# Laying the three matrices of an expert behind one another and fetching two of them as one transfer

**Profile.** One profiled execution on the slowest core, in us unless ns is written; L12 is line 12 of the kernel. 1 busy time (PEld: TensorE's weight loads), 2 busy tenths in 40 slices (PEclk: granted clock), 3 DMA queues, 4 the chain that ended last, 5 costly groups with the idle time before them and its releaser, 6 DMA issues.

```text
span 1494.6 us, 23102 instructions
## 1 busy us (share of the span) xinstructions
PE 1394.5 (93%) x8472; PEld 1152.7 (77%) x8472; DVE 1085.8 (73%) x1526; ACT 857.6 (57%) x1028; POOL 390.8 (26%) x282
## 2 busy tenths in 40 slices
PE   5999899999999999998999679999999999999983
PEld 4788788888877788787888568888888877777771
DVE  4766776444558677773666778999998888888876
ACT  5644353334456555553444447777777777777764
POOL 2000111111143000000222234665543333333431
PEclk9999999999999999999999879999999999999996
DMA  8344431222131110114666559999999999999987
GB/s 279 103 159 143 145 106 53 107 81 82 65 95 48 57 58 29 29 57 136 218 246 231 198 176 356 391 388 393 393 393 389 381 369 374 374 379 377 375 283 291
DMA packets 63242, 329.12 MB, mean 220 GB/s; under 512 B 11862, under 2 KB 18406, under 8 KB 50882
## 3 DMA queue, kind: packets, MB, share of 16 engines
q1 hardware_dynamic: 45906, 278.60, 49.0%
q0 software_dynamic: 17264, 49.56, 10.9%
HBM read 285.06 MB, written 51.80 MB: 225 GB/s over the span
## 4 chain that ended last, share of the span: by engine, by line
PE 32%; DMA 13%; issue 3%; DVE 3%; ACT 3%; SPq 0%; POOLq 0%; POOL 0%; DVEq 0%; ACTq 0%
PE acc L96 10%; PE acc L98 9%; PE acc L97 9%; DMA plain<-in_w_gate 8%; DMA odd_gate<-in_w_gate 3%; ACT shared L1871 2%; PE acc L2497 1%; PE acc L2527 1%; PE acc L2075 1%; DMA s_h_rows<-plain 1%; DVE split L1876 1%; PE acc L2086 1%; DVE plain L2662 0%; DVE plain L2700 0%; DMA plain<-s_h_rows,plain 0%
## 5 line engine op out<-in xcount | busy, mean ns | idle before, releaser
L96 PE MATMUL acc<-shared,split 128*128 128x512 f32 x936 | 376.1, 402 | 6.8 <-DVE split L1876 3.5
L98 PE MATMUL acc<-shared,split 128*128 128x512 f32 x936 | 367.6, 393 | 0.0
L1876 DVE TENSOR_TENSOR even_lo<-plain,shared 128x4096 fp32r<-128x4096 f32 x48 | 211.7, 4420 | 7.0 <-ACT shared L1871 5.9
L96 PEld LDWEIGHTS acc<-shared,split 128*128 128x128 f32 x936 | 177.7, 190 | 43.7 <-DVE split L1876 3.7
L96 PE MATMUL pa<-shared,a_xT_hi 128*128 128x512 f32 (+1 forms) x480 | 193.6, 403 | 16.5 <-DVE a_w_lo L737 14.2
L98 PEld LDWEIGHTS acc<-shared,split 128*128 128x128 f32 x936 | 176.9, 189 | 38.2
L1871 ACT CAST shared<-plain 128x4096 fp32r<-128x4096 f32 x48 | 174.3, 3634 | 36.3 <-DMA plain<-in_w_up 13.9
L98 PE MATMUL pa<-shared,a_xT_lo 128*128 128x512 f32 (+1 forms) x480 | 186.9, 389 | 0.0
L97 PE MATMUL acc<-even_lo,split 128*128 128x512 f32 x384 | 150.6, 392 | 0.0
L1876 DVE TENSOR_TENSOR split<-odd_rest,shared 128x4096 fp32r<-128x4096 f32 x31 | 137.1, 4422 | 6.1 <-ACT shared L1871 5.8
L2392 POOL DMA_INDIRECT plain<-s_h_rows,plain x32 | 133.1, 4158 | 21.9 <-issue 12.4
(11 more groups left out here) (352 smaller groups left out, 2741.2 us busy)
## 6 DMA issues: line engine op xcount, KB each, us to landing
plain<-in_w_gate SPq DMA_DIRECT2D x16, 2048.0 KB
plain<-in_w_up SPq DMA_DIRECT2D x16, 2048.0 KB
plain<-in_w_down SPq DMA_DIRECT2D x16, 2048.0 KB
odd_rest<-in_w_down SPq DMA_DIRECT2D x16, 2048.0 KB
odd_gate<-in_w_gate SPq DMA_DIRECT2D x16, 2048.0 KB, 19.8
odd_rest<-in_w_up SPq DMA_DIRECT2D x16, 2048.0 KB, 20.7
a_x_turned<-in_x_turned SPq DMA_DIRECT2D x24, 512.0 KB, 3.5
a_x_row<-in_x SPq DMA_DIRECT2D x12, 512.0 KB, 5.0
```

What stands on the lines that cost most here:

```text
L96: pe.matmul(out, st_hi, mv_hi, start=first, stop=False)
L98: return pe.matmul(out, st_lo, mv_hi, start=False, stop=last)
L1876: eng.tensor_tensor(self.w_lo[half][m], self.raw[half][m][:, 0:4096], self.w_hi[m].bitcast(F32), ALU.subtract).then_inc(self.s_wlo[m], 1)
```

**Old kernel.**

| what | value |
|---|---|
| timed runs, median (lowest to highest) | 1497.72 us (1496.84 to 1500.19) |
| profiled execution, its own time | 1496.44 us |
| its span in the profile | 1494.6 us |
| mean granted TensorE clock | 0.975 of full |
| PE busy / DVE busy / ACT busy / POOL busy | 93% / 73% / 57% / 26% |
| DMA | 329.12 MB, mean 220 GB/s |
| queue q1 (issued by SyncE) | 45,906 packets, 278.60 MB |
| queue q0 (issued by GpSimd) | 17,264 packets, 49.56 MB |
| loads of 512 KB in the first stage, issue to landing | 3.5 us |

**Task.**

```python
def expert_block(args):
    xb, e = args                                   # 128 token rows, one expert
    return (jax.nn.silu(xb @ w_g[e]) * (xb @ w_u[e])) @ w_d[e]

y_pad = lax.map(expert_block, (x_pad.reshape(nb, MOE_BLOCK, D), blk_e)).reshape(P, D)
contrib = (y_pad[dest] * flat_w[order][:, None]).astype(h.dtype)
y = jnp.zeros((T, D), h.dtype).at[tok_sorted].add(contrib)
```

**Change tried.** On the host the three matrices of an expert are put behind one another for each partition, so that one partition's share is 48 KB in one piece of DRAM (before, each matrix had a tensor of its own with 16 KB for a partition). In SBUF the three raw matrices of an odd block now stand in one tensor over the same places as before. Gate and up are fetched as one transfer of 4 MB, 32 KB for a partition, with one semaphore; down is a transfer of 2 MB as before. The combined transfer waits for the use of up two blocks earlier, where the one of gate waited for the use of gate. The order on the queue, (gate, up)(n), down(n-1), stays. In the mixer's stage the pair of expert 0 is issued in tile 3 (before: gate in 3, up in 5), down of expert 0 in tile 7 and down of expert 1 in tile 9 as before, and the pair of expert 1 behind the last tile as before. Places, splits and matmuls are unchanged.

```diff
-        self.raw = [[place.at([P, 4096], F32, 16 * m * KB) for m in range(3)],
-                    [odd_gate, odd_rest[:, 0:4096], odd_rest[:, 4096:8192]]]
+        self.raw_all = [place.at([P, 12288], F32, 0), odd_raw[:, 0:12288]]
+        self.raw = [[whole[:, m * 4096:(m + 1) * 4096] for m in range(3)] for whole in self.raw_all]
...
-        self.s_raw = [[sem(f"raw{half}_{m}") for m in range(3)] for half in range(2)]
+        self.s_taken_in, self.s_given = ([sem(f"{n}{half}") for half in range(2)] for n in ("taken_in", "given"))
+        self.s_raw = [[self.s_taken_in[half], self.s_taken_in[half], self.s_given[half]] for half in range(2)]
...
-    def load(self, sp, w_exp, e, m, half):
-
-        sp.dma_start(self.raw[half][m][:, 0:4096], w_exp[m][e]).then_inc(self.s_raw[half][m], 16)
+    def load_in(self, sp, w_exp, e, half):
+
+        sp.dma_start(self.raw_all[half][:, 0:8192], w_exp[e][:, 0:8192]).then_inc(self.s_taken_in[half], 16)
+
+    def load_out(self, sp, w_exp, e, half):
+
+        sp.dma_start(self.raw_all[half][:, 8192:12288], w_exp[e][:, 8192:12288]).then_inc(self.s_given[half], 16)
...
-                if t in (3, 5, 7):
-                    ex.load(sp, w_exp, 0, (t - 3) // 2, 0)
+                if t == 3:
+                    ex.load_in(sp, w_exp, 0, 0)
+                elif t == 7:
+                    ex.load_out(sp, w_exp, 0, 0)
                 elif t == 9:
-                    ex.load(sp, w_exp, 1, 2, 1)
+                    ex.load_out(sp, w_exp, 1, 1)
             sp.wait_ge(s_po, TILES)
-            for m in range(2):
-                ex.load(sp, w_exp, 1, m, 1)
+            ex.load_in(sp, w_exp, 1, 1)
...
-            def load(n, half, pieces):
+            def load_in(n, half):
                 e = expert(n)
-                for m in pieces:
-                    sp.wait_ge(ex.used(m), n - 1)
-                    ex.load(sp, w_exp, e, m, half)
+                sp.wait_ge(s_up, n - 1)
+                ex.load_in(sp, w_exp, e, half)
+
+            def load_out(n, half):
+                e = expert(n)
+                sp.wait_ge(s_y, n - 1)
+                ex.load_out(sp, w_exp, e, half)
...
-                load(n, half, (0, 1))
-                load(n - 1, 1 - half, (2,))
+                load_in(n, half)
+                load_out(n - 1, 1 - half)
...
+    arrays["w_exp"] = np.concatenate([np.asarray(inputs[key])[0].reshape(NE, P, 4096)
+                                      for key in ("w_exp_gate", "w_exp_up", "w_exp_down")], 2)
```

More of the change, by code:

```diff
@@ L1823, with __init__ @@
 class Experts:
-    def __init__(self, shared, split, plain, even_lo, odd_gate, odd_rest, x_late, sem):
+    def __init__(self, shared, split, plain, even_lo, odd_raw, x_late, sem):
         self.x_late = x_late
@@ L2350, in step @@
                 n = 2 * r + half
-                load(n, half, (0, 1))
-                load(n - 1, 1 - half, (2,))
-            load(2, 0, (0, 1))
+                load_in(n, half)
+                load_out(n - 1, 1 - half)
+            load_in(2, 0)
             step(1, 1)
@@ L2362, in _ @@
                 step(last, half)
-            load(2 * last + 1, 1, (2,))
+            load_out(2 * last + 1, 1)
             for half in range(2):
@@ L2756 @@
 WEIGHTS = {"g_mix": "g_mix", "w_in": "w_in", "log_decay": "ret_log_decay", "gn_g": "ret_gn_g",
-           "g_q": "mla_q_norm_g", "g_kv": "mla_kv_norm_g", "w_out": "w_out", "g_ffn": "g_ffn", "w_rg": "w_router_group", "w_re": "w_router_expert",
-           "w_gate": "w_exp_gate", "w_up": "w_exp_up", "w_down": "w_exp_down"}
+           "g_q": "mla_q_norm_g", "g_kv": "mla_kv_norm_g", "w_out": "w_out", "g_ffn": "g_ffn", "w_rg": "w_router_group", "w_re": "w_router_expert"}
 def latent_weights(w_q_up, w_kv_up):
@@ L2798, in build @@
             phase_latent(nc, block, sems, space, lat, ahead, d["x"], d["w_out"], mixT, *rest)
-        w_exp = [d[n].rearrange("e (p k) n -> e p (k n)", p=P) for n in ("w_gate", "w_up", "w_down")]
+        w_exp = d["w_exp"]
         sems = later
@@ L2805, in build @@
         even_lo = nc.alloc_sbuf_tensor_at("even_lo", [P, 12288], F32R, offset=plain_base)
-        odd_gate = nc.alloc_sbuf_tensor_at("odd_gate", [P, 4096], F32, offset=shared_base + 4 * 12288)
-        odd_rest = nc.alloc_sbuf_tensor_at("odd_rest", [P, 8192], F32, offset=split_base)
+        assert split_base == shared_base + 4 * SHARED_WORDS
+        odd_raw = nc.alloc_sbuf_tensor_at("odd_raw", [P, 12288], F32, offset=shared_base + 4 * 12288)
         x_late = nc.alloc_sbuf_tensor_at("x_late", [P, 4 * D], F32, offset=shared_base)
-        ex = Experts(shared, split, plain, even_lo, odd_gate, odd_rest, x_late, lambda name: phase_sem(nc, sems, "e_" + name))
+        ex = Experts(shared, split, plain, even_lo, odd_raw, x_late, lambda name: phase_sem(nc, sems, "e_" + name))
         acc = ctx.enter_context(nc.psum_tensor("acc", [P, 4096], F32))
```

**Estimate beforehand.** It took TensorE and the DMA engines as both nearly full, the DMA engines holding the stage from 1150 us on. 1497.7 us plus 5.3 us for the late first refill and 3 us of gaps gave 1506 us, range 1488 to 1524 us.

**Effect.** Change in run time: +0.55%.

The changed kernel takes 1506.21 us (median; 1504.87 to 1507.89), against 1497.28 us for the kernel before: a ratio of 1.0055, with a 95% interval of 1.0037 to 1.0073. It is slower by 8.9 us in the medians (the median of before is now that of four runs, one more than in the table ahead). The profiled execution has a span of 1506.0 us, 11.4 us above the one of before; it was the slowest of the four runs of the changed kernel, so the traces show more of a difference than the medians.

A forecast was written before the change was run, and what follows sets the result against it.

The forecast's parts named there:

- the joint transfer would need about 15 us: Expert stage: 4.19 MB at 377 GB/s take 11.1 us, by estimate 13 us beside the gathers, plus about 2 us fixed.
- The larger loss that it feared: Expert stage: landing time of 17 us or more, costing half a microsecond and more per step, 1520 us; slower overall 0.62.
- a step would stay at 18.59 us: Expert stage from 1150 us on: step length unchanged while the joint transfer lands within 16.0 us of issue.
- The term for gaps: Expert stage: queue nearly runs dry in each step, about 0.1 us in each of 30 steps, 3 us.
- a first refill that is issued later: First refill in the expert stage: DMA engines idle while its issue comes later, 5.3 us once.
- forecast of 8.3 us: Whole kernel: predicted loss added to 1497.7 us, giving 1506 us.
- one of 1.2 us for the first twelve steps: First twelve expert steps: their part of the small gaps forecast at about 0.1 us in each of 30 steps.
- the strongest way to a faster kernel: Expert stage: 32 KB pieces move a little faster than 16 KB ones, giving about 1491 us; chance of faster 0.24.
- the up to 10 us that the forecast saw in the later steps: From 1150 us on: the 3.4% of idle PE over some 290 us come back, less 3 us for the later start.
- the second issue: SyncE's queue in the expert stage: the change removes one issue per step, said to cost nothing.

**Why the time came out as forecast although two of its terms did not hold.**

The change made the kernel slower, 1506.21 us against 1497.28 us, ratio 1.0055 (1.0037 to 1.0073). **The main cause is that gate and up now have one completion: the split of gate can't begin before up has landed.** With two transfers of 2 MB, issued as early as before, and only this wait added, the kernel took 1504.43 us, against 1498.14 us with the new layout alone: 6.3 us. The wait takes away the room that let the first twelve expert steps run at TensorE's own pace of 17.75 us; after the change only the first step does.

How the room works. The raw matrices of block n+2 go into the places of block n. From the issue of their load to the start of step n+2 there are two steps, less the place of the issue within its step. Before the change gate was issued 5.46 us into a step, and behind its landing 11.1 us were needed (split on ScalarE, subtraction and hidden on VectorE, transpose and last matmuls on TensorE). At 17.75 us a step that allowed 18.9 us from issue to landing. Gate's landing took 11.9 us at first. It grew to 16.9, 20.5 and 21.3 us: at a share of 1.01 the DMA engines were behind TensorE, and the landing time rose by about 1.6 us in every two steps (from 11.2 us at 929 us to 19.3 us at 1106 us), so that by this estimate they deliver one expert in some 18.6 us. So TensorE ran free for twelve steps, and then at the pace of the DMA engines, 18.77 us a step. After the change the pair is issued 10.9 us into a step, which allows 13.5 us, and takes 14.6 to 15.4 us from the start: the steps are at about 18.6 us at once. With only the wait added, up's landing decides: up is issued 10.8 us into a step, which leaves 13.6 us, and after five fast steps the chain waits for it (issued at 1007.93 us, it took 14.95 us). Eleven steps of the changed kernel that lose 0.9 us each are the 10.0 us that the first twelve steps lost in the traces.

The Trainium skill, page "DMA: Bandwidth & Descriptors", section "Why a DMA increments its semaphore by 16 and not by 1", tells that the semaphore counts the DMA engines of a transfer, each when its last data have landed. By that a single transfer over gate and up has no mark at which gate alone is known to be there. No run here tests this; what the joint landing costs is the 6.3 us of the kernel with only the wait added.

The steps of the prediction, one by one:

- It said that the joint transfer would need about 15 us from issue to landing, most of the 21.22 us of gate having been queueing. This held: 15.24 us in the chain, 15.3 us in the median. The larger loss that it feared, from a landing time of 17 us or more, did not come.
- It said that a step would stay at 18.59 us, as up to 16.0 us from issue to landing could be borne. For the later steps the length held, though not the reserve: the sixteen steps behind the first twelve took 18.67 us each after the change and 18.77 us before. The 16.0 us came from taking two steps as twice 18.59 us, where the trace of before has 37.8 us from 1192.21 to 1230.04; behind a landing there are 11.1 us and not 10.4, so that at 18.59 us only 15.3 us can be borne, just what the transfer takes. For the first twelve steps it did not hold at all. The stretch before 1150 us, with PE busy 99.95%, was read and then left out of the sum, while at 17.75 us a step the landing may take only 13.5 us. The term for gaps, 0.1 us in each of 30 steps, was in truth 0.83 us in each of twelve steps and -0.1 us in each of the next sixteen.
- It charged 5.3 us once for a first refill that is issued later, as idle time of the DMA engines that is never made up. With only this refill late, and gate landing by itself, the kernel took 1499.31 us, ratio 0.9995 to the kernel before; with the issue of gate late in every step it took 1498.17 us. The DMA engines stood idle there before as well, at a share of 0.67 between 890 and 900 us, and the late refill used that gap. In the changed kernel they do idle longer (share 0.48 there, and nothing moved from 899 to 902 us, before the second refill). In the kernel with gate issued late in every step the share fell to 0.38 there, and the time stayed. So the idle time by itself has no price here; whether it has one beside the joint landing is not shown.
- So it is luck that the forecast of 8.3 us came so near to the 8.9 us. Two errors of opposite sign met: a term of 5.3 us for idle time that cost nothing where it was tried alone, and one of 1.2 us for the first twelve steps that is 10.0 us.
- As the strongest way to a faster kernel it named that larger pieces move faster. There may be something of it: with all waits of the change but two transfers of 2 MB the kernel took 1510.62 us, so the joining itself saves 4.4 us. It is less than what the joint landing and the late issue cost together, 12.5 us above the layout alone. And of the up to 10 us that the forecast saw in the later steps, only 1.5 us came back in sixteen of them. Whether the saving comes from the pieces or from the second issue, which follows the first by about half a microsecond and whose removal the forecast put at nothing, was not separated.
- It did not name the mixer, where the 4 MB of the first expert's gate and up now stand in tile 3. With this pair fetched as before in two tiles the changed kernel took 1506.26 us, ratio 1.0039 (1.0025 to 1.0053) to the kernel before; it is not shown to cost anything.

The two causes don't add up simply. Issuing gate 5.3 us later is free while gate lands by itself (1498.17 us against 1498.14 us), but with the joint landing it costs 6.2 us more (1510.62 us against 1504.43 us) while there are two transfers, and with one transfer of 4 MB 1.8 us (1506.21 us against 1504.43 us). The traces fit the account of the room: gate landing by itself but issued late still leaves seven fast steps, the joint landing with early issues five, both together one. That this is the whole reason was not tested apart.

**What to carry to other kernels.**

Joining two loads whose consumers start at different times makes the first one as late as the second; before doing so, work out for the fastest steps of the loop, not for the average or the latest, how long a load may take (steps of prefetch times the step, less the place of the issue, less the work behind the landing) and compare it with the landing time of the joint transfer. A stage in which PE is full and the DMA share is 1.00 at once may be living on a queue that grows: look at the landing time in several windows, since its growth tells how many fast steps are left, and any change that takes room away costs these steps. A refill that was issued later at a point where the DMA engines were idle anyway cost nothing here.

**What was not expected of the hardware.**

- Rows of 16 KB that lie 48 KB apart in DRAM were read as fast as one piece of 2 MB: 1498.14 us, ratio 0.9998 (0.9988 to 1.0007).
- In the chains around 1150 us a transfer of 4 MB landed 15.24 us after its issue, and of two transfers of 2 MB the second landed 14.78 to 15.37 us after its own issue, beside the same other traffic. The Trainium skill, page "DMA: Bandwidth & Descriptors", section "Anatomy of one DMA — SWDGE (gpsimd) path", has a fixed part of about 2 us for a transfer, fitted on GpSimd's path. On SyncE's queue here two such parts did not show one behind the other: the second transfer cost about the 0.5 us of its issue.
- GpSimd's gathers of token rows (28 between 900 and 1440 us) took 4,391 ns each before and 1,286 ns after, though they and their bytes are unchanged, while its small copies went from 2,794 to 3,881 ns. Spans on GpSimd are rough, and the cause was not looked into. GpSimd's own work is at most 1% of the chain of waits from 900 to 1440 us in the kernel after. Two landings of its gathers stand on that chain, at 1406 and 1426 us, and none did before; the time behind the first 28 steps differs by only 0.4 us.
